# Expert tokens by indirect DMA and transposes, expert outputs through DRAM, in a two-layer trunk kernel

**Trace summary.** How to read it: one execution, slowest core, us unless ns; L and a number is a source line. 1 busy time by engine, 2 the same in 40 slices (tenths; PEclk the granted TensorE clock), 3 DMA queues, 4 the chain that set the end, 5 groups by cost and what they waited for, 6 DMA issues and landing times.

```text
span 1556.5 us, 20105 instructions
## 1 busy us (share of the span) xinstructions
PE 1516.0 (97%) x7263; PEld 1251.4 (80%) x7263; DVE 1188.1 (76%) x938; ACT 985.0 (63%) x843; POOL 12.8 (1%) x24
## 2 busy tenths in 40 slices
PE   7989999999999999999999999999999999999996
PEld 7968888878987788888888878878888888887884
DVE  6775444445985778878888897888888888889785
ACT  4864333334674667767767766776776776777674
POOL 0100000000000000000000000000000000000000
PEclk9999999999999999999999999999999999999998
DMA  8535555554401499989999999998998999999992
GB/s 303 190 135 189 189 187 179 178 182 149 139 14 55 166 328 367 355 316 354 359 343 334 368 350 316 363 368 305 363 362 311 368 361 341 317 371 352 319 356 97
DMA packets 216481, 428.00 MB, mean 275 GB/s; under 512 B 7632, under 2 KB 9680, under 8 KB 216448
## 3 DMA queue, kind: packets, MB, share of 16 engines
q1 hardware_dynamic: 214912, 425.75, 77.5%
q10 hardware_dynamic: 1536, 1.80, 0.4%
HBM read 426.48 MB, written 1.05 MB: 275 GB/s over the span
## 4 chain that ended last, share of the span: by engine, by line
PE 92%; DVE 4%; ACT 2%; issue 1%; DMA 1%; POOL 0%; DVEq 0%; SPq 0%; ACTq 0%; POOLq 0%
PE ps L1080 28%; PE ps L1082 27%; PE ps L1081 27%; PE ps L1251 3%; PE ps L1337 2%; PE ps L1179 2%; DVE w_lo L657 1%; PE ps L1347 1%; PE ps L1133 1%; DMA res<-in_x 0%; ACT w_hi L370 0%; DVE xt_lo L679 0%; DMA grow<-in_norm_out 0%; DVE sq_sum L880 0%; DVE rg L758 0%
## 5 line engine op out<-in xcount | busy, mean ns | idle before, releaser
L657 DVE TENSOR_TENSOR w_lo<-raw,w_hi 128x2048 fp32r<-128x2048 f32 x404 | 921.9, 2294 | 263.7 <-ACT w_hi L370 263.5
L370 ACT ACTIVATE w_hi<-raw 128x2048 fp32r<-128x2048 f32 x404 | 774.1, 1919 | 359.5 <-PE ps L1082 358.9
L1080 PE MATMUL ps<-w_lo,xe_hi 128*128 128x512 f32 x896 | 360.2, 402 | 3.1 <-DVE w_lo L657 3.1
L1082 PE MATMUL ps<-w_hi,xe_hi 128*128 128x512 f32 x896 | 353.4, 394 | 0.0
L1081 PE MATMUL ps<-w_hi,xe_lo 128*128 128x512 f32 x896 | 353.3, 394 | 0.0
L1080 PE MATMUL ps<-w_lo,ht_hi 128*128 128x512 f32 x560 | 221.8, 396 | 2.6 <-DVE ht_lo L989 1.4
L1082 PE MATMUL ps<-w_hi,ht_hi 128*128 128x512 f32 x560 | 222.0, 396 | 0.0
L1081 PE MATMUL ps<-w_hi,ht_lo 128*128 128x512 f32 x560 | 221.6, 396 | 0.0
L1080 PEld LDWEIGHTS ps<-w_lo,xe_hi 128*128 128x128 f32 x896 | 168.9, 188 | 45.3 <-DVE w_lo L657 9.0
L1082 PEld LDWEIGHTS ps<-w_hi,xe_hi 128*128 128x128 f32 x896 | 168.6, 188 | 39.5
L1081 PEld LDWEIGHTS ps<-w_hi,xe_lo 128*128 128x128 f32 x896 | 168.9, 189 | 36.5
(11 more groups left out here) (208 smaller groups left out, 1319.1 us busy)
## 6 DMA issues: line engine op xcount, KB each, us to landing
raw<-in_moe_w_gate_up SPq DMA_DIRECT2D x224, 1024.0 KB, 7.2
raw<-in_moe_w_down SPq DMA_DIRECT2D x112, 1024.0 KB, 6.9
raw<-in_ffn_w_gate_up SPq DMA_DIRECT2D x28, 1024.0 KB, 5.1
raw<-in_ffn_w_down SPq DMA_DIRECT2D x14, 1024.0 KB, 5.0
raw<-in_cnv_w_pw SPq DMA_DIRECT2D x12, 1024.0 KB, 5.0
raw<-in_rec_w_in SPq DMA_DIRECT2D x8, 1024.0 KB, 12.0
raw<-in_rec_w_out SPq DMA_DIRECT2D x4, 1024.0 KB, 5.6
res<-in_x SPq DMA_DIRECT2D x2, 512.0 KB, 5.4
```

The costliest lines, as they stand in the source:

```text
L370: nc.scalar.activation(w_hi[:, part, :], raw[:, slot_n, :], ACT.Copy).then_inc(hi_ready, 1)
L657: nc.vector.tensor_tensor(w_lo[:, part, :], raw[:, slot_n, :], w_hi[:, part, :].bitcast(F32), ALU.subtract).then_inc(lo_ready, 1)
L1080: nc.tensor.matmul(dst, sh, ml, start=start, stop=False, skip_group_check=loose)
L1082: return nc.tensor.matmul(dst, sh, mh, start=False, stop=stop, skip_group_check=loose)
```

**Timings so far.**

| | before |
|---|---|
| median of the runs | 1556.95 us |
| span of the profiled execution (its own time is this span) | 1556.5 us |
| PE busy | 1516.0 us, 97% |
| DVE busy | 1188.1 us, 76% |
| ACT busy | 985.0 us, 63% |
| POOL busy | 12.8 us, 1% |
| chain that ended last, PE's share | 92% |
| HBM read, written | 426.48 MB, 1.05 MB |
| load of an expert's unit, issue to landing | 7.2 us (gate, up), 6.9 us (down) |

**Reference program.**

```python
def swiglu(h, w_gate_up, w_down):
    gu = h @ w_gate_up                       # 1024 x 7168
    g, up = jnp.split(gu, 2, axis=-1)
    return (jax.nn.silu(g) * up) @ w_down    # 3584 x 1024

def moe_swiglu(h, router, w_gate_up, w_down):
    bsz, seq, d = h.shape
    hf = h.reshape(bsz * seq, d)
    logits = (hf @ router).astype(jnp.float32)
    vals, idx = lax.top_k(logits, TOP_K)     # 2 of 8
    weights = jax.nn.softmax(vals, axis=-1)
    gates = jnp.sum(jax.nn.one_hot(idx, N_EXPERTS, dtype=jnp.float32) * weights[..., None], axis=1)
    y = jnp.zeros_like(hf)
    for e in range(N_EXPERTS):
        y = y + gates[:, e:e + 1] * swiglu(hf, w_gate_up[e], w_down[e])
    return y.reshape(bsz, seq, d)
```

**Change tried.** Experts 1 to 7 no longer gather by matmuls. The normed rows are written to DRAM once. For each expert TensorE multiplies `pick` with the token numbers (two matmuls of 2 columns), which gives the row number of each slot, and GpSimd issues an indirect DMA that fetches the 128 rows; TensorE turns them with eight transposes, in the sixth step of the expert before. Outputs of experts 0 to 6 go from PSUM to SBUF in float32 (ScalarE) and to DRAM by slot; four indirect DMAs read for each token its two rows while expert 7 runs, and VectorE adds them with their weights in the last four steps. A token's choice that is expert 7 reads a row of zeros there, as expert 7's output is still scattered by matmuls at the end. The first down projection of an expert starts the PSUM sum itself, so the two matmuls with zeros that opened the banks go. The pass for over 128 tokens keeps the code of before, under semaphores of its own.

```diff
+
+
+WIDE = NE - 1
...
+        xn_rows = nc.dram_tensor("xn_rows", (SEQ, D), F32, kind="Internal").ap()
+        y_rows = nc.dram_tensor("y_rows", (WIDE * P + 1, D), F32, kind="Internal").ap()
+        xg, ye = normed_f[:, 0, :], normed_f[:, 1, :]
+        yr = [t[:, :, :].rearrange("p k n -> p (k n)").bitcast(F32) for t in (xt_hi, xt_lo)]
 
...
+                           zeros[0:2, :].bitcast(F32)).then_inc(zero_row, 16)
+
+            pool.wait_ge(xs_ready, TT)
+            pool.dma_start(xn_rows.rearrange("(t p) d -> p t d", p=P), normed_f[:, :, :]).then_inc(xn_landed, 16)
+
+            def store_rows(e):
+                pool.wait_ge(ye_full, e + 1)
+                pool.dma_start(y_rows[e * P:(e + 1) * P, :], ye).then_inc(y_landed, 16)
+
+            def fetch_tokens(n):
+                pool.wait_ge(source_r, n)
+                if n > 1:
+                    pool.wait_ge(gathered, 2 * n)
+                nc.gpsimd.indirect_dma_start(xg, None, xn_rows, bass.IndirectOffsetOnAxis(
+                    ap=source[:, n:n + 1], axis=0)).then_inc(xg_landed, 16)
+
+            pool.wait_ge(xn_landed, 16)
+            fetch_tokens(1)
+            for e in range(1, WIDE):
+                store_rows(e - 1)
+                fetch_tokens(e + 1)
+            store_rows(WIDE - 1)
+            pool.wait_ge(y_landed, 16 * WIDE)
+            pool.wait_ge(zero_row, 16)
+            pool.wait_ge(rows_r, 1)
+            for r in range(2):
+                for t in range(TT):
+                    nc.gpsimd.indirect_dma_start(yr[r][:, t * D:(t + 1) * D], None, y_rows, bass.IndirectOffsetOnAxis(
+                        ap=row_ids[:, r * TT + t:r * TT + t + 1], axis=0)).then_inc(yr_landed, 16)
             root_of_var(4)
 
 
...
+            def wide_pass(first):
 
...
+                def take_output(e, used):
+                    act.wait_ge(units_used, used)
+                    act.wait_ge(xn_landed, 16)
+                    if not isinstance(e, int) or e > 0:
+                        act.wait_ge(y_landed, 16 * e)
+                    nc.scalar.activation(ye, ps[:, 4:6, :].rearrange("p b n -> p (b n)"), ACT.Copy).then_inc(ye_full, 1)
+
+                def step(e, j, output_of_last=False, skip=0):
+                    s = NB * e + j
+                    for k in range(skip, 2):
+                        split_hi(first - 2 + k, s)
+                    if output_of_last:
+                        take_output(e - 1, first - 2 + RAW * s)
+                    for k in (2, 3):
+                        split_hi(first - 2 + k, s)
+                    silu(s, first + RAW * s)
+                    round_hidden(s - 1)
+                    for k in (4, 5):
+                        split_hi(first - 2 + k, s)
...
+            def wide_pass(first):
+
+                def make_pick(n, used):
+                    if used is not None:
+                        dve.wait_ge(*used)
                     for t in range(TT):
-                        ins = nc.vector.tensor_scalar(pick[:, t, :], iota[:, p * P:(p + 1) * P],
+                        ins = nc.vector.tensor_scalar(pick[:, t, :], iota[:, 0:P],
                                                       slot[:, t, bass.ds(n, 1)], None, ALU.is_equal)
                     ins.then_inc(pick_r, 1)
 
+                def take_source(n):
+                    dve.wait_ge(source_t, n)
+                    nc.vector.tensor_copy(source[:, bass.ds(n, 1)], ps[:, 3, 0:1]).then_inc(source_r, 1)
+
...
+                def step(e, j, skip=0, pick_of=None, pick_used=None, fetch=None):
+                    s = NB * e + j
+                    for k in range(skip, 4):
+                        split_lo(first - 2 + k, s)
+                    if pick_of is not None:
+                        make_pick(pick_of, pick_used)
+                    rest_hidden(s - 1)
+                    for k in (4, 5):
+                        split_lo(first - 2 + k, s)
+                    hidden(s, first + 2 + RAW * s)
+                    if fetch is not None:
+                        take_source(fetch)
+
+                def find_rows():
+
+                    flat = "p t e -> p (t e)"
+                    small_slots = cmp_gt[:, :, 0, :]
+                    nc.vector.tensor_tensor(row_at[:, :, :], slot[:, :, 0:NE], base_row[:, :, :], ALU.add)
+                    link(nc.vector.tensor_scalar(small_slots, slot[:, :, 0:NE], P - 0.5, None, ALU.is_lt))
+                    link(nc.vector.tensor_tensor(row_at[:, :, :], row_at[:, :, :], small_slots, ALU.mult))
+                    link(nc.vector.memset(row_at[:, :, WIDE:NE], 0.0))
+                    for r in range(2):
+                        link(nc.vector.tensor_scalar(wanted[:, :, :].rearrange(flat), rank[:, :, :].rearrange(flat),
+                                                     float(r), None, ALU.is_equal))
+                        link(nc.vector.tensor_tensor(cmp_eq[:, :, r, :], wanted[:, :, :], gate[:, :, :], ALU.mult))
+                        nc.vector.tensor_reduce(weight[:, r, :], cmp_eq[:, :, r, :], AX.X, ALU.add)
+                        link(nc.vector.tensor_tensor(wanted[:, :, :], wanted[:, :, :], row_at[:, :, :], ALU.mult))
+                        link(nc.vector.tensor_reduce(rows[:, r * TT:(r + 1) * TT], wanted[:, :, :], AX.X, ALU.add))
+                    nc.vector.tensor_scalar(row_ids[:, :], rows[:, :], float(WIDE * P), None, ALU.add).then_inc(rows_r, 1)
+
+                def combine(n):
+                    r, t = n // TT, n % TT
+                    dve.wait_ge(yr_landed, 16 * 2 * TT)
+                    if r:
+                        dve.wait_ge(combined, t + 1)
+                    nc.vector.scalar_tensor_tensor(
+                        out=res[:, t, :], in0=yr[r][:, t * D:(t + 1) * D], scalar=weight[:, r, t:t + 1], in1=res[:, t, :],
+                        op0=ALU.mult, op1=ALU.add).then_inc(combined, 1)
+
+                make_pick(0, None)
+                dve.wait_ge(consts, 11)
+                nc.vector.tensor_copy(token_ids[:, :, :], tokens[:, :, :]).then_inc(pick_r, 1)
+                softmax()
+                split_lo(first + 2)
+                tokens_in(0)
+                for k in range(3, 6):
+                    split_lo(first + k)
+                hidden(0, first + 4)
+                step(0, 1, skip=2, pick_of=1, pick_used=(gathered, 2), fetch=1)
+                find_rows()
+                with dve.Fori(2, NB) as j:
+                    step(0, j)
+                tokens_in(1)
+                with dve.Fori(1, WIDE) as e:
+                    step(e, 0, pick_of=e + 1, pick_used=(source_t, e))
+                    step(e, 1, fetch=e + 1)
+                    with dve.Fori(2, NB) as j:
+                        step(e, j)
+                    tokens_in(e + 1)
+                with dve.Fori(0, NB - 4) as j:
+                    step(WIDE, j)
+                for n in range(4):
+                    step(WIDE, NB - 4 + n)
+                    combine(n)
+                last = first + NE * EXPERT_UNITS - 2
+                split_lo(last)
+                rest_hidden(NE * NB - 1)
+                split_lo(last + 1)
+                for c in range(2):
+                    s = slice(c * NC, (c + 1) * NC)
+                    dve.wait_ge(ye_hi_r, 1 + c)
...
+            def wide_pass(first):
 
...
+                def down(s, base, rounds=0, fresh=False):
+                    pe.wait_ge(m_htlo, 1 + s)
+                    for c in range(2):
+                        q = weights(base + c, rounds)
+                        for k in range(4):
+                            ins = project(ps[:, 4 + c, :], (ht_hi[:, 0, k, :], ht_lo[:, 0, k, :]), q, k,
+                                          start=(fresh and k == 0), stop=False, loose=True)
+                        ins.then_inc(units_used, 1)
...
+                def find_source(n):
+
+                    pe.wait_ge(pick_r, n + 2)
+                    if not isinstance(n, int) or n > 1:
+                        pe.wait_ge(source_r, n - 1)
+                    for t in range(TT):
+                        ins = nc.tensor.matmul(ps[:, 3, 0:2], pick[:, t, :], token_ids[:, t, :],
+                                               start=(t == 0), stop=(t == TT - 1))
+                    ins.then_inc(source_t, 1)
+
+                def turn_fetched(n):
+
+                    pe.wait_ge(xg_landed, 16 * n)
+                    pe.wait_ge(xe_lo_r, 2 * n)
+                    for k in range(KT):
+                        ins = nc.tensor.transpose(ps[:, 6 + k // 4, (k % 4) * P:(k % 4 + 1) * P],
+                                                  xg[:, k * P:(k + 1) * P], ident[:])
+                        if k % 4 == 3:
+                            ins.then_inc(gathered, 1)
+
+                def step(e, j, fresh=False, fetch=None):
+                    s = NB * e + j
+                    pe.wait_ge(m_sil, s)
+                    gate_or_up(0, first - 2, s)
+                    turn(s - 1)
+                    if fetch is not None:
```

(194 more changed lines are left out.)

98 lines of the change are left out of this document (58 added, 40 removed).

**Effect.** The kernel now needs 2.4% less time.

The kernel after takes 1519.47 us (median of 4 runs, 1515.25 to 1519.96) against 1556.2 us (1555.1 to 1558.43) for the kernel before beside it: ratio 0.9756, 95% interval 0.9743 to 0.9768, some 37 us less. The forecast was 1517 us, between 1509 and 1537.

The account below looks back on a forecast made before the run. TensorE was taken to bound the experts, busy 126.76 of 127.21 us. Gains of 32.4 us (experts 1 to 6), 2.8 (expert 0) and 6.2 (expert 7), about 41, gave 1517 us, between 1509 and 1537.

Parts of the forecast that it names:

- VectorE's relief: Rival in the half-change follow-ups: less VectorE work sets the gain; inputs alone stay within 3 us of before; no chance given.
- 5.4 us from each of experts 1 to 6: Experts 1 to 6: time outside the seven plain steps falls from 7.0 us to 1.6, 32.4 us in all.
- the small terms: Per expert, over its plain steps: 0.4 us of stalls kept and 0.3 us estimated for two tiny matmuls.
- The eight transposes: Per expert, turning the fetched rows on TensorE: 0.11 us each, as four take 0.44, so 0.9 us.
- The step that missed: expert 0: Expert 0 drops one gather and its bank opening and gains the new work: 2.8 us less.
- VectorE's room in a plain step: VectorE, busy 14.8 of 17.2 us, has room to add the last read-back and loses more work than it gets.
- The doubt about the transfers: Experts' weights need 370 GB/s; at 360 the gain is some 15 us, at 343 near 1587 us; slower 0.06.
- The read-back: Expert 7: last read-back added while VectorE has room; expert 7 drops 5.85 us and the ninth gather, 6.2 with turns.

**Why the prediction was right.**

**The main cause.** TensorE set the pace of the experts, and the change took matmuls out of it. The period of an expert fell from 127.21 to 121.51 us while PE stayed busy without a gap. On one chip the kernel before took 1556.45 us. With the fetch of the inputs alone, and all of the output side's matmuls and VectorE's additions left in, it took 1536.27 us and an expert 124.96 on average, as the matmuls taken out foretell; a gain that came from VectorE's relief would have left both as before. With the outputs through DRAM alone it took 1536.28 and an expert 124.38. So each half is worth 20.2 us, and both took 37 us off, to 1519.48 there (1519.47 against 1556.2 in the first comparison, ratio 0.9756, 0.9743 to 0.9768).

**The sum.** The prediction took 5.4 us from each of experts 1 to 6 (32.4), 2.8 from expert 0 and 6.2 from expert 7, about 41. The first profile shows 34.4, a loss of 0.2, and 6.0, so some 40. That profile is of the fastest run. In a second one, whose run took the median time (1519.48 us), the three are 34.3, a loss of 0.5, and 4.2, so 38. Experts 1 to 6 gave slightly more than forecast, as the small terms were set too high: it kept 0.4 us of stalls and estimated 0.3 us for the two tiny matmuls with which TensorE finds the row numbers, and the chain has 0.24 and 0.22. PE's idle time in an expert went from 0.45 us to none. The eight transposes were priced by the four that turn the hidden values (0.44 us), and took 0.87. Each is 272 ns long in the trace and they overlap. The Trainium skill, in TensorE: Matmul & The Clock Gate, section "PE-mode transpose", gives about 275 ns for a 128x128 transpose in a kernel, in a passage on bf16. The trace agrees on the length, here in float32, and the chain shows that a row of them costs 0.11 us apiece.

**The step that missed: expert 0.** The prediction expected 2.8 us from expert 0, where one gather and an opening of the banks go, and it took 0.2 us more than before (122.8 against 122.6). Of the miss of some 4 us between the forecast gain of 41 and the medians' 37 this is the largest term. In the kernel before the gather of expert 1 came after the second step, when its `pick` (the 0/1 matrix) was made, and PE waited for VectorE nowhere in expert 0. Now two tiny matmuls stand inside the second step, where VectorE, just starting the experts' stage, has two weight splits of 2.3 us to make first: PE waited 1.9 us for `pick`. Then a copy and fifteen small operations on the row numbers, 2.7 us on VectorE from 546.4 to 549.1, came between two weight splits, and PE waited 1.5 us for w_lo. The chain at the two waits:

```profile
533.44 4.40 DVE w_lo L793 x2
537.85 0.41 DVE pick L1104 x2
...
549.12 2.30 DVE w_lo L793
551.47 0.50 PE ps L1327
```

Together these are 3.4 us, where 3.0 were missing. With the fetch alone (`pick` and the tiny matmuls behind the second step, no row search) and with the outputs alone (no tiny matmuls) PE waited for VectorE nowhere in expert 0, which took 120.1 and 121.6 us. With the tiny matmuls moved one step later and the small operations two, the wait for `pick` went and expert 0 took 120.5 us against 123.1 (the kernel 1514.36 us, in intervals that overlap), while the wait for w_lo (1.4 us) moved along with the small operations. The prediction had looked at VectorE's room in a plain step (14.8 us busy of 17.2) and said that it loses more work than it gets, which is true of the whole and not of this one place.

**The doubt about the transfers.** The prediction gave some weight to a kernel held back by DMA, with transfers that hold only 360 or even 343 GB/s. They carried 372 with PE never short of weights, so the doubt did not come true in experts 1 to 6. It was not far off: with a store of 512 KB added in each step of experts 1 to 6 (one run) the rate stopped at 392 GB/s, the expert grew from 121.5 to 124.5 us and the kernel to 1537.53. So the change used up much of the room: 346 of 392 before, 372 after. The 343 of one step in the kernel before was what that kernel asked for, since ScalarE waited for no weight unit in the experts' stage then. The Trainium skill, in HBM Reference, section "Specifications (TRN2)", puts a core's share at about 358 GB/s when both cores of a pair stream, and about 425 for a core alone, limited by its DMA engines. Here one core ran, the 372 is above the share, as that page would have it, and the limit that this mix of loads and stores showed, 392, is below the 425.

**The read-back.** The prediction held that VectorE would have room to add the rows read back in the last expert, and took nothing for their transfer. Four indirect DMAs for 2 MB are issued within some 11 us beside the weights: in two profiles of the same kernel ScalarE waited 4.1 and 9.6 us for landed weights in this stage, and the last expert with the end took 145.5 and 147.3 us. Of these 1.8 us, 1.5 arise in the two steps behind the read-back. So against the 6.2 us that the prediction took from expert 7, 6.0 and 4.2 came.

**The medians against the profiles.** The profiled spans differ by 43.5 us, the medians by 37. Of the spans' difference 3.4 us lie ahead of the experts, in stages that the change leaves alone, where the granted clock fell to 0.79 (340 to 348 us) and 0.77 (465 to 480) in the profile of before, and to 0.89 only in the second of these in that of after; the kernel after in a second profile had its first gather 1.7 us later. The runs of the kernel after alone spread over 0.3% (1515.25 to 1519.96).

**What to carry to other kernels.**

A matmul with a 0/1 matrix that only moves rows costs the engine that sets the pace; when that engine is TensorE and busy all the time, an indirect DMA plus transposes moves the same rows for far less of its time (eight transposes in 0.87 us and two tiny matmuls in 0.2, against 32 matmuls in 3.52), if the row numbers are known some steps ahead; with the output side gone too, an expert cost TensorE 1.3 us over its plain steps in place of 7.0. Count the engine's time per stage, price what is left by rows of the same kernel, and look separately at the start of the stage, where the engines that feed it have no lead and small work in the wrong order becomes a wait. Before adding traffic, measure how far the transfers are from their ceiling by adding more of it, since the rate read from a kernel that waits for no transfer is a demand and not a limit.

**What the runs showed of the hardware.**

The transfers of this core stopped at 392 GB/s with 1 MB weight loads and 512 KB stores mixed (one run), and the time from issue to landing of a load rose from 7.6 to 12.9 us. At a demand of 372 GB/s the landing time was 7.6 us, hardly above the 7.2 at 346. So here that time told that the limit was reached, and hardly that it was near; the DMA share read 0.98, 1.02 and 1.05 in the three.

An indirect DMA of 128 rows of 4 KB kept GpSimd for 2.5 us (mean of seven) and its rows landed 8.8 us after the issue (median); in the kernel with the added stores they took 7.0:

```profile
L392 POOL DMA_INDIRECT normed_f<-xn_rows,source x7 | 17.7, 2533 | 110.4 <-DVE source L1110 110.4
...
normed_f<-xn_rows,source POOLq DMA_INDIRECT x7, 8.8
```
